# The halo tokens' latent sums: sixteen more columns beside the last pair of heads, in place of products of their own

## The chip, the cores and the metric

One Trainium2 chip, all 8 of its NeuronCores. Every core runs the same program on its own 128 of the 1024 tokens; there is no exchange between cores. The metric is the device time of one execution in microseconds, which is that of the slowest core. TensorE is the matrix engine, VectorE and ScalarE work elementwise on its results, GpSimd helps, SyncE issues the DMAs.

## The reference

One decoder layer in f32. What matters here is the latent attention (MLA) and what joins it:

```python
h = rms_norm(x, g_pre_mix)
z = h @ w_in                      # q, k, v, gate of the retention; c_q, c_kv, k_pe of the MLA
y_ret = silu(g_r) * group_norm(retention_chunkwise(q_r, k_r, v_r))
kv = rms_norm(c_kv, g_kv_a) @ w_ukv        # per head: 64 columns for keys, 64 for values
pr = softmax(causal(q_m @ k_m.T * scale))  # 8 heads
y_mla = pr @ v_m
x = x + rms_norm(concat([y_ret, y_mla]) @ w_o, g_post_mix)
u = causal_depthwise_conv(rms_norm(x, g_pre_ffn) @ w_up)   # width 3
```

The convolution of width 3 looks two tokens back. So a core needs x after the attention for its own 128 tokens and for the 2 before them, which are called the halo.

## The kernel before

**Tiles.** A core holds 130 columns (`OWN`): 2 halo tokens and its 128 own ones. It works over a window of 1024 slots (`SEQ`), 8 tiles of 128 (`TILES`). It keeps the latents (c_kv after its norm, 128 wide) instead of keys and values: the attention of head n is probabilities times latents, and only then comes the product with the value half of `w_ukv` ("value products", L1817).

**Precision.** Where f32 would be slow on TensorE, an operand is split in a high part (fp32r) and a low part, which is the f32 value minus the high part. `PASSES` is high x high, high x low, low x high: three fast products for one. A plain f32 product shows as two records in the profile. ScalarE writes the high part of the transposed probabilities (`copy_probs`, L929), VectorE the low part (L1304), both from PSUM banks 4 and 5.

**The attention's loop.** For n = 0 to 8, TensorE runs `score(n)`, then work of the retention, then `attend` of a pair of heads (two heads side by side are 256 columns), then `turn_probs(n - 2)`, which transposes probabilities. n = 8 (`HEADS`) is the halo: 8 heads x 2 tokens make 16 rows of scores, and 16 columns per tile after the transpose. They had a tile of their own, `halo_T`, in plain f32, and products of their own, `attend_halo` (L1758 to L1763), which write 16 columns of bank 6 when the last pair's result has been copied out of it.

**Order behind the loop.** The order is written out by hand in `tensor_program`. `add_retained(half, blocks)` adds the retention's half of the output product (`add_mix`, L1772) for some of the 8 output blocks: two f32 products, four records, for each block. It has no link to the attention and is used to fill in. The order is: half 1 of blocks 0 to 2, `turn_probs(8)`, `attend(3)`, blocks 3 and 4, `attend_halo`, block 5, the value products, blocks 6 and 7. Then TensorE waits for the four `y_mla` copies (ScalarE L967, VectorE L1331) and adds the attention's half for all blocks, 64 records, which finish the units of `w_o` one by one.

**Waits.** `attend(pair)` waits for `pT_lo`, the count of low parts, and for `av_copied`. The value products wait for `av_copied` 5: ScalarE's `copy_av` brings bank 6 to `o_lat` after each pair (L936) and after the halo (L939). Each engine works its list in order.

**Weights.** SyncE's queue brings units of 512 KB into a ring of 15 slots. A unit is fetched as soon as TensorE has counted off the unit that held its slot (`unit_done`, L589).

Of the kernel before, what the change touches and what calls it, by code (L numbers as in the profile page):

```python
# [19 lines left out]
P = 128  # L20
# [3 lines left out]
SEQ = 1024  # L24
PLE_DIM = 256
HEADS = 8
# [17 lines left out]
TILES = SEQ // P  # L44
KD = D_MODEL // P
KQ = Q_RANK // P
KE = PLE_DIM // P
PAIRS = HEADS // 2
FF_TILES = D_FF // P
HALO = 2  # L50
OWN_TOKENS = SEQ // CORES
OWN = HALO + OWN_TOKENS
# [20 lines left out]
PAD_ROWS = 3 * ROPE_DIM  # L73

SEQ_MASK = 2 * P

F32 = mybir.dt.float32
F32R = mybir.dt.float32r
I32 = mybir.dt.int32
ALU = mybir.AluOpType  # L80
ACT = mybir.ActivationFunctionType
# [152 lines left out]
def place(nc, ctx, io):  # L234

    m = Keep()
# [5 lines left out]
    def sem(name):  # L242
        return ctx.enter_context(nc.semaphore(name))
# [55 lines left out]
    def late(name, cols, dt=F32):  # L299
        first = taken[0]  # L300
        taken[0] += -(-cols // 8) * 8
        assert taken[0] <= limit[0], (name, taken[0], limit[0])
        return nc.alloc_sbuf_tensor_at(name, [P, cols], dt, offset=room_base + 4 * first)[:, :]
# [48 lines left out]
    m.qp_raw, m.qp_cos, m.qp_sin, m.qp = (cols(n, 2) for n in ("qp_raw", "qp_cos", "qp_sin", "qp"))  # L352
    m.qp_hi = cols("qp_hi", 2, F32R)
    at_start(first)
    m.prob_T = [late(f"probs_T{i}", 2 * SEQ, F32R).rearrange("p (t z n) -> p t z n", t=TILES, z=2) for i in range(2)]
    m.halo_T = late("halo_probs_T", TILES * HEADS * HALO).rearrange("p (t n) -> p t n", t=TILES)

    lat_hi = turned("lat_hi", 3 * SEQ, TILES * KV_RANK, F32R)
    lat_lo = nc.alloc_sbuf_tensor_at("lat_lo", [P, TILES * KV_RANK], F32R, offset=rows_base + 4 * 6 * RET_WIDTH)[:, :]
# [34 lines left out]
    s = m.s = Keep()  # L394
# [80 lines left out]
    s.prob_turned = sem("prob_turned")  # L475
    s.pT_hi = sem("pT_hi")
    s.pT_lo = sem("pT_lo")
    s.pT_halo = sem("pT_halo")
    s.lat_part_hi = sem("lat_part_hi")
    s.lat_part_lo = sem("lat_part_lo")  # L480
    s.av_done = sem("av_done")
# [268 lines left out]
def scalar_program(act, m):  # L750
    s, ps = m.s, m.ps
# [129 lines left out]
    gain = m.gains[:, G_KV:G_KV + 1]  # L881
# [39 lines left out]
    def copy_probs(n):  # L921

        act.wait_ge(s.prob_turned, n + 1)
        if n % 2 == 0 and 2 <= n < HEADS:
            act.wait_ge(s.av_done, n // 2)
        for c in range(2):
            src, tiles = ps[:, 4 + c, :].rearrange("p (t n) -> p t n", t=4), slice(4 * c, 4 * c + 4)
            if n < HEADS:
                act.activation(m.prob_T[0][:, tiles, n % 2, :], src, ACT.Copy).then_inc(s.pT_hi, 1)  # L929
            else:  # L930
                act.activation(m.halo_T[:, tiles, :], src[:, :, 0:HEADS * HALO], ACT.Copy).then_inc(s.pT_halo, 1)

    def copy_av(pair):
        act.wait_ge(s.av_done, pair + 1)
        if pair < PAIRS:
            act.activation(m.o_lat[:, 2 * pair:2 * pair + 2, HALO:OWN], ps[:, 6, 0:2 * P].rearrange("p (z n) -> p z n", z=2), ACT.Identity,  # L936
                           scale=gain).then_inc(s.av_copied, 1)
        else:
            act.activation(m.o_lat[:, :, 0:HALO], ps[:, 6, 0:HEADS * HALO].rearrange("p (h n) -> p h n", h=HEADS), ACT.Identity,  # L939
                           scale=gain).then_inc(s.av_copied, 1)  # L940


# [1 line left out]
    late = {2: [gather_halo], 4: [lambda: copy_o(0)], 6: [lambda: square_o(0), lambda: square_o(1)]}  # L944
# [16 lines left out]
            step()  # L961

    copy_av(PAIRS - 1)
    copy_av(PAIRS)
    for pair in range(0, PAIRS, 2):
        act.wait_ge(s.uv_done, pair + 1)
        act.activation(m.mix[:, PAIRS + pair, :], ps[:, 4 + pair, 0:OWN], ACT.Copy).then_inc(s.y_mla, 1)  # L967
# [4 lines left out]
    for k in range(KD):  # L972
        i = k // 2
# [79 lines left out]
def vector_program(dve, m):  # L1053
    s, ps = m.s, m.ps
# [13 lines left out]
    a, whole = m.angle, m.whole  # L1068
# [163 lines left out]
    gain = m.gains[:, G_KV:G_KV + 1]  # L1232
# [67 lines left out]
    def copy_probs(n):  # L1300
        for c in range(2):
            src, tiles = ps[:, 4 + c, :].rearrange("p (t n) -> p t n", t=4), slice(4 * c, 4 * c + 4)
            dve.wait_ge(s.pT_hi, 2 * n + c + 1)
            dve.tensor_tensor(m.prob_T[1][:, tiles, n % 2, :], src, m.prob_T[0][:, tiles, n % 2, :].bitcast(F32), ALU.subtract).then_inc(s.pT_lo, 1)  # L1304

    first = {3: [lambda: mask_sT(2)]}
    early = {1: [lambda: mask_sT(0)], 2: [lambda: mask_sT(1)],
             6: [lambda: centre_o(0), lambda: centre_o(1)], 7: [lambda: variance(1)]}
    late = {2: [gather_halo], 3: [lambda: mask_sT(3)],
            7: [refine_o, lambda: gate_o(0)], 8: [lambda: gate_o(1)]}  # L1310
    for n in range(HEADS + 2):
        if n == 1:
            top(n)
        if 1 <= n <= HEADS + 1:
            invert(n - 1)
        if n == HEADS - 1:
            variance(0)
        for step in first.get(n, []):
            step()
        if n <= HEADS and n != 1:  # L1320
            top(n)
        for step in early.get(n, []):
            step()
        if 0 <= n - 2 < HEADS:
            copy_probs(n - 2)
        for step in late.get(n, []):
            step()
# [6 lines left out]
    for i in range(QUARTERS):  # L1334
        dve.wait_ge(s.mix_sq, i + 1)
        for z in range(2):
            b = 2 * i + z
# [135 lines left out]
def tensor_program(pe, m):  # L1473
    s, ps = m.s, m.ps
# [150 lines left out]
    for u, pairs, banks in ((U_UQ, PAIRS, (0, 5)), (U_UQ + 1, 2, (1,))):  # L1625
# [3 lines left out]
        for r in range(pairs):  # L1629
            for k in range(KQ):  # L1630
                last = pe.matmul(ps[:, banks[r // 2], (r % 2) * OWN:(r % 2 + 1) * OWN], w[:, k, r, :], m.cq[:, k, :], start=(k == 0),  # L1631
                                 stop=(k == KQ - 1))
# [59 lines left out]
    for pair in range(PAIRS):  # L1692
        for z in range(2):
            rows = slice(z * NOPE, (z + 1) * NOPE)
            last = pe.matmul(ps[:, QL_BANKS[2 * (pair // 2) + z], (pair % 2) * OWN:(pair % 2 + 1) * OWN], uk[rows, pair * P:(pair + 1) * P],
                             m.qn[rows, pair, :], start=True, stop=True)
# [35 lines left out]
    def turn_probs(n):  # L1732
        rows = P if n < HEADS else HEADS * HALO
        pe.wait_ge(s.prob_ready, n + 1)
        for t in range(TILES):

            if n >= 1 and t % 4 == 0:
                pe.wait_ge(s.pT_lo, 2 * n - 1 + t // 4)
            last = pe.transpose(ps[:, 4 + t // 4, (t % 4) * P:(t % 4) * P + rows], m.prob[0:rows, n % 3, t * P:(t + 1) * P],  # L1739
                                m.ident[0:rows, 0:rows])  # L1740
        last.then_inc(s.prob_turned, 1)

    def attend(pair):

        pe.wait_ge(s.pT_lo, 4 * pair + 4)
        if pair == 0:

            pe.wait_ge(s.sT_ready, 8)
            pe.wait_ge(s.lat_part_lo, 1)
        else:  # L1750
            pe.wait_ge(s.av_copied, pair)
        for t in range(TILES):
            for a, b in PASSES:
                last = pe.matmul(ps[:, 6, 0:2 * P], m.lat_parts[a][:, t, :], m.prob_T[b][:, t, :, :], start=(t == 0 and a + b == 0),  # L1754
                                 stop=(t == TILES - 1 and a == 1))
        last.then_inc(s.av_done, 1)

    def attend_halo():  # L1758
        pe.wait_ge(s.pT_halo, 2)
        pe.wait_ge(s.av_copied, PAIRS)  # L1760
        for t in range(TILES):
            last = pe.matmul(ps[:, 6, 0:HEADS * HALO], m.lat[:, t, :], m.halo_T[:, t, :], start=(t == 0), stop=(t == TILES - 1))
        last.then_inc(s.av_done, 1)  # L1763

    retention = {1: [lambda: score_slots(0)], 2: [lambda: score_slots(1)], 3: [lambda: score_slots(2), lambda: score_slots(3)],
# [9 lines left out]
    def add_retained(half, blocks):  # L1775
        pe.wait_ge(s.y_ret, half + 1)
        for b in blocks:
            for k in range(2 * half, 2 * half + 2):
                add_mix(b, k)
# [24 lines left out]
    add_retained(0, range(KD // 2, KD))  # L1804
    add_retained(1, range(0, 3))
    turn_probs(HEADS)
    attend(PAIRS - 1)
    add_retained(1, range(3, 5))
    attend_halo()
    add_retained(1, range(5, 6))  # L1810

    uv = take(U_UV)
    pe.wait_ge(s.av_copied, PAIRS + 1)
    for pair in range(PAIRS):
# [1 line left out]
            rows, cols = slice(z * NOPE, (z + 1) * NOPE), slice(pair * P + z * NOPE, pair * P + (z + 1) * NOPE)  # L1816
            last = pe.matmul(ps[rows, 4 + pair, 0:OWN], uv[:, cols], m.o_lat[:, 2 * pair + z, :], start=True, stop=True)  # L1817
        last.then_inc(s.uv_done, 1) if pair < PAIRS - 1 else last.then_inc(s.unit_done, 1)

    add_retained(1, range(6, KD))  # L1820


    pe.wait_ge(s.y_mla, PAIRS)
    for b in range(KD):
        for k in range(PAIRS, KD):
            last = add_mix(b, k)
# [220 lines left out]
```

## Time and profile before

| | us |
|---|---|
| median of 2 runs | 355.98 (355.62 to 356.34) |
| the profiled execution | 355.5 |
| its span on the slowest core (core 6) | 353.7 |
| spans of the 8 cores | 350.6 to 353.7 |
| TensorE busy (core 6) | 340.7, 96% |
| VectorE busy | 214.3, 61% |
| ScalarE busy | 156.4, 44% |

The span runs from the first to the last instruction of a core; the time of an execution also holds what lies around it. A busy TensorE is not TensorE at its peak, since its products are pipelined and their records overlap: the pace is read from the distance between starts. The page has the shares, the chain of waits says what released what, and the timelines give single instructions.

### The profile page before, as it was taken

The page shows a single profiled execution, that of the slowest core. Times are in us where ns is not written, and L with a number is a line of the kernel's source. Part 1 is how long each engine was busy: PE and PEld are TensorE (multiplying, and loading weights), DVE is VectorE, ACT ScalarE, POOL GpSimd, SP SyncE. Part 2 cuts the span into 40 slices and gives each one's busy share as a digit, 9 for nine tenths or more (in the row PEclk, how much of TensorE's full clock was granted, in tenths as well). Part 3 has the DMA queues.
Part 4 walks back from the last instruction along what each step waited for, and adds up shares of the span by engine and source line. Part 5 has one row for each costly group of instructions (what it writes and reads, how often), then busy time and mean ns, then how long its engine had stood idle before and what let it go on. Part 6 is the DMA issues. An engine that isn't in the chain of part 4 may idle for free.

```text
span 353.7 us, 7414 instructions; the slowest of 8 cores (350.6 to 353.7 us)
## 1 busy us (share of the span) xinstructions
PE 340.7 (96%) x2422; PEld 310.7 (88%) x2422; DVE 214.3 (61%) x471; ACT 156.4 (44%) x326; POOL 68.2 (19%) x105
## 2 busy tenths in 40 slices
PE   7989999999999999999999999999999999999992
PEld 6978889999999999878879997999999999998792
DVE  0599893546403336874677036488876667876864
ACT  4564731432402234754564124555544344554633
POOL 2232675505414260031212000000000000000003
PEclk9999999999999999999999999999999999999788
DMA  7998899133000399960000089999999999993001
GB/s 185 310 316 276 287 296 322 50 118 121 2 0 0 113 315 319 326 196 2 0 4 2 5 293 287 326 283 287 335 303 325 322 320 320 325 315 127 2 1 59
DMA packets 20061, 68.92 MB, mean 195 GB/s; under 512 B 2228, under 2 KB 3640, under 8 KB 20024
## 3 DMA queue, kind: packets, MB, share of 16 engines
q1 hardware_dynamic: 19448, 67.58, 60.0%
q10 hardware_dynamic: 576, 0.87, 0.9%
q8 instruction: 20, 0.33, 0.4%
q14 instruction: 17, 0.14, 0.2%
HBM read 67.92 MB, written 0.52 MB: 194 GB/s over the span
## 4 chain that ended last, share of the span: by engine, by line
PE 81%; DVE 6%; issue 5%; DMA 3%; ACT 2%; SPq 1%; DVEq 0%; POOLq 0%; POOL 0%; ACTq 0%
PE banks L1573 27%; PE banks L1490 22%; PE banks L1865 7%; PE banks L1772 4%; PE banks L1898 4%; PE banks L1754 3%; DMA w_raw<-in_w_kvl 3%; PE banks L1729 3%; PE banks L1739 2%; PE banks L1547 1%; PE banks L1723 1%; PE banks L1843 1%; PE banks L1631 1%; DVE rope_cos L1097 1%; DVE part L1379 1%
## 5 line engine op out<-in xcount | busy, mean ns | idle before, releaser
L1573 PEld LDWEIGHTS banks<-h_own,unit_slot 128*128 128x128 f32 x864 | 100.8, 190 | 2.1 <-issue 0.4
L1573 PE MATMUL banks<-h_own,unit_slot 128*128 128x130 f32 x864 | 101.9, 275 | 0.1
L1490 PE MATMUL banks<-w_kvl,x_part 128*128 128x336 f32 (+1 forms) x504 | 93.0, 343 | 2.4 <-DVE w_kvl L1060 1.6
L1490 PEld LDWEIGHTS banks<-w_kvl,x_part 128*128 128x128 f32 x504 | 82.8, 188 | 11.3 <-issue 3.6
L1004 ACT ACTIVATE conv_acc<-up_normed,gains 128x128 f32<-128x128 f32 x44 | 19.4, 487 | 27.7 <-DVE up_normed L1375 27.6
L1865 PE MATMUL banks<-part,ffn_inner 128*128 128x512 f32 x88 | 27.8, 405 | 0.0
L1388 DVE SCALAR_TENSOR_TENSOR conv_acc<-up_normed,gains,conv_acc 128x128 f32<-128x128 f32 x88 | 25.1, 346 | 2.2 <-ACT conv_acc L1004 2.1
L1119 DVE SCALAR_TENSOR_TENSOR rope_products<-banks,rstd_x,rope_cos 128x512 f32<-128x512 f32 x8 | 6.0, 750 | 33.5 <-PE banks L1490 33.0
L788 ACT ACTIVATE lat_raw<-banks,rstd_x 128x160 f32<-128x160 f32 x8 | 3.1, 393 | 52.0 <-PE banks L1490 52.0
L739 POOL TENSOR_TENSOR rstd_row<-total_row,neghalf 128x1 f32<-128x1 f32 x2 | 1.1, 552 | 113.5 <-DVE total_row L1423 113.5
L1060 DVE SCALAR_TENSOR_TENSOR w_kvl<-w_raw,w_kvl 128x592 fp32r<-128x592 f32 x16 | 14.1, 893 | 12.0 <-ACT w_kvl L757 12.0
L730 POOL TENSOR_SCALAR probs<-probs,inverse 128x1024 f32<-128x1024 f32 (+1 forms) x9 | 10.1, 1123 | 53.1 <-DVE inverse L1298 53.1
L995 ACT ACTIVATE part<-unit_slot 128x1024 fp32r<-128x1024 f32 x18 | 18.5, 1043 | 0.1
L1865 PEld LDWEIGHTS banks<-part,ffn_inner 128*128 128x128 f32 x88 | 15.9, 188 | 2.7
L1011 ACT ACTIVATE gelu<-conv_acc 128x128 f32<-128x128 f32 x22 | 6.8, 310 | 22.6 <-DVE conv_acc L1388 22.6
L1865 PE MATMUL banks<-part_rows,ffn_inner 128*128 128x512 f32 x44 | 16.1, 407 | 0.0
L1375 DVE TENSOR_TENSOR up_normed<-banks,norm_own 128x260 f32<-128x260 f32 x22 | 9.4, 426 | 10.8 <-PE banks L1573 10.6
L1379 DVE TENSOR_TENSOR part<-unit_slot,part 128x1024 fp32r<-128x1024 f32 x13 | 15.7, 1218 | 0.0
L1304 DVE TENSOR_TENSOR probs_T<-banks,probs_T 128x512 fp32r<-128x512 f32 x16 | 10.3, 684 | 9.0 <-ACT probs_T L929 9.0
L1772 PE MATMUL banks<-mix,unit_slot 128*128 128x130 f32 x128 | 15.3, 276 | 0.0
L1772 PEld LDWEIGHTS banks<-mix,unit_slot 128*128 128x128 f32 x128 | 14.7, 190 | 0.2 <-issue 0.2
L1379 DVE TENSOR_TENSOR part<-unit_slot,part_rows 128x1024 fp32r<-128x1024 f32 x12 | 14.6, 1216 | 0.0
(229 smaller groups left out, 557.8 us busy)
## 6 DMA issues: line engine op xcount, KB each, us to landing
unit_slot<-in_units SPq DMA_DIRECT2D x98, 512.0 KB, 7.6
w_raw<-in_w_kvl SPq DMA_DIRECT2D x7, 596.0 KB, 11.7
x_row<-in_x_rows SPq DMA_DIRECT2D x8, 512.0 KB, 7.2
x_raw<-in_x_turned SPq DMA_DIRECT2D x6, 512.0 KB, 4.6
row_gains<-in_row_gains SPq DMA_DIRECT2D x2, 512.0 KB
mask_raw<-in_masks SPq DMA_DIRECT2D x1, 640.0 KB, 4.1
consts<-in_consts SPq DMA_DIRECT2D x1, 582.0 KB, 10.7
x_own<-in_x_own SPq DMA_DIRECT2D x1, 520.0 KB, 9.3
```

The lines of the kernel that those rows point to most:

```text
L995: act.activation(m.parts[0][i % PARTS], m.slots[u % RING], ACT.Copy).then_inc(s.part_hi, 1)
L1004: act.activation(m.acc[:, j % 2, i, :], m.up[:, j % 2, i, HALO:OWN], ACT.Identity, scale=m.gains[:, C_TAP2 + c:C_TAP2 + c + 1], bias=m.gai ...
L1060: dve.scalar_tensor_tensor(m.w[1][:, k, cols], m.w_raw[:, k, cols], m.w_in[:, k, 0:1], m.w[0][:, k, cols].bitcast(F32), ALU.mult, ALU.subt ...
L1379: dve.tensor_tensor(m.parts[1][i % PARTS], m.slots[MOVING[i] % RING], m.parts[0][i % PARTS].bitcast(F32), ALU.subtract).then_inc(s.part_lo, 1)
L1388: return dve.scalar_tensor_tensor(acc, z[:, i, HALO - back:OWN - back], m.gains[:, tap + c:tap + c + 1], acc, ALU.mult, ALU.add)
L1490: last = pe.matmul(out, m.x[xi][t][:, k, :], m.w[wi][:, k, a:b], start=(k == 0 and xi + wi == 0), stop=(k == KD - 1 and (xi, wi) == end))
L1573: last = pe.matmul(out, w[:, k, :], acts[:, k, :], start=(k == 0), stop=(k == KD - 1))
L1729: last = pe.matmul(out, lat[a], m.lat_T[b][:, cols], start=False, stop=(a == 1))
L1754: last = pe.matmul(ps[:, 6, 0:2 * P], m.lat_parts[a][:, t, :], m.prob_T[b][:, t, :, :], start=(t == 0 and a + b == 0), stop=(t == TILES - ...
L1772: return pe.matmul(ps[:, MIX_BANKS[b // 2], (b % 2) * OWN:(b % 2 + 1) * OWN], w[:, k * P:(k + 1) * P], m.mix[:, k, :], start=(k == 0 and b ...
L1865: last = pe.matmul(ps[:, 4 + c, :], m.f[a][:, j % F_SLOTS, :], column_half(m.parts[b][j % PARTS], c), start=(j == 0 and a + b == 0), stop= ...
L1898: return pe.matmul(ps[:, 4 + q, 0:COLS], m.x2_T[a][:, k, :], column_block(m.parts[b][(FF_TILES + k) % PARTS], q), start=False, stop=(k == ...
```

## The change

The halo's 16 columns get room beside each tile's 256 columns of a pair, in both parts: `all_T` has 272 columns (`WIDE`) per tile, of which `prob_T` is the first 256 and `halo_T` the last 16. The halo's probabilities are now split like the others: ScalarE writes the high part and counts it in `pT_hi`, and VectorE has two subtractions of 128x64 more, counted in `pT_lo`. `attend` of the last pair takes all 272 columns and so waits for two more low parts; `attend_halo` is gone. ScalarE copies the halo's 16 columns right behind the last pair's 256. TensorE's order behind `turn_probs(8)` is now: blocks 3 to 5, `attend(3)`, blocks 6 and 7, the value products, and at once the attention's half.

```diff
+WIDE = 2 * P + HEADS * HALO
@@ place
-    m.prob_T = [late(f"probs_T{i}", 2 * SEQ, F32R).rearrange("p (t z n) -> p t z n", t=TILES, z=2) for i in range(2)]
-    m.halo_T = late("halo_probs_T", TILES * HEADS * HALO).rearrange("p (t n) -> p t n", t=TILES)
+    m.all_T = [late(f"probs_T{i}", TILES * WIDE, F32R).rearrange("p (t n) -> p t n", t=TILES) for i in range(2)]
+    m.prob_T = [part[:, :, 0:2 * P].rearrange("p t (z n) -> p t z n", z=2) for part in m.all_T]
+    m.halo_T = [part[:, :, 2 * P:WIDE] for part in m.all_T]
@@ scalar_program, copy_probs and copy_av
-                act.activation(m.halo_T[:, tiles, :], src[:, :, 0:HEADS * HALO], ACT.Copy).then_inc(s.pT_halo, 1)
+                act.activation(m.halo_T[0][:, tiles, :], src[:, :, 0:HEADS * HALO], ACT.Copy).then_inc(s.pT_hi, 1)
...
+        if pair == PAIRS - 1:
+            act.activation(m.o_lat[:, :, 0:HALO], ps[:, 6, 2 * P:WIDE].rearrange("p (h n) -> p h n", h=HEADS), ACT.Identity,
                            scale=gain).then_inc(s.av_copied, 1)
...
     copy_av(PAIRS - 1)
-    copy_av(PAIRS)
@@ vector_program, copy_probs
+            else:
+                dve.tensor_tensor(m.halo_T[1][:, tiles, :], src[:, :, 0:HEADS * HALO], m.halo_T[0][:, tiles, :].bitcast(F32),
+                                  ALU.subtract).then_inc(s.pT_lo, 1)
...
-        if 0 <= n - 2 < HEADS:
+        if 0 <= n - 2 <= HEADS:
             copy_probs(n - 2)
@@ tensor_program, attend
-        pe.wait_ge(s.pT_lo, 4 * pair + 4)
+        width = WIDE if pair == PAIRS - 1 else 2 * P
+        pe.wait_ge(s.pT_lo, 4 * pair + 4 + (2 if pair == PAIRS - 1 else 0))
...
-                last = pe.matmul(ps[:, 6, 0:2 * P], m.lat_parts[a][:, t, :], m.prob_T[b][:, t, :, :], start=(t == 0 and a + b == 0),
+                last = pe.matmul(ps[:, 6, 0:width], m.lat_parts[a][:, t, :], m.all_T[b][:, t, 0:width], start=(t == 0 and a + b == 0),
                                  stop=(t == TILES - 1 and a == 1))
         last.then_inc(s.av_done, 1)
-
-    def attend_halo():
-        pe.wait_ge(s.pT_halo, 2)
-        pe.wait_ge(s.av_copied, PAIRS)
-        for t in range(TILES):
-            last = pe.matmul(ps[:, 6, 0:HEADS * HALO], m.lat[:, t, :], m.halo_T[:, t, :], start=(t == 0), stop=(t == TILES - 1))
-        last.then_inc(s.av_done, 1)
...
     turn_probs(HEADS)
+    add_retained(1, range(3, 6))
     attend(PAIRS - 1)
-    add_retained(1, range(3, 5))
-    attend_halo()
-    add_retained(1, range(5, 6))
+    add_retained(1, range(6, KD))
...
-    add_retained(1, range(6, KD))
```

## Rows read from the trace of the kernel before

**Rows 1.** The page: busy us, share, instructions; shares of the chain that ended last
```profile
PE 340.7 (96%) x2422; PEld 310.7 (88%) x2422; DVE 214.3 (61%) x471; ACT 156.4 (44%) x326; POOL 68.2 (19%) x105
...
PE 81%; DVE 6%; issue 5%; DMA 3%; ACT 2%; SPq 1%; DVEq 0%; POOLq 0%; POOL 0%; ACTq 0%
```

**Rows 2.** The chain in order of time, core 6: start us, us, what
```profile
36.95 13.11 PE banks L1490 x72
...
202.18 8.25 PE banks L1772 x72
```

**Rows 3.** Timeline of TensorE, 194.8 to 204 us: start us, us, engine, line
```profile
194.80 0.51 PE L1754 MATMUL banks<-probs_T,lat_hi 128*128 128x256 f32 x2
...
195.26 0.40 PE L1754 MATMUL banks<-probs_T,lat_hi 128*128 128x256 f32 x2
...
197.39 0.40 PE L1754 MATMUL banks<-probs_T,lat_hi 128*128 128x256 f32 x2
197.63 0.28 PE L1754 MATMUL banks<-probs_T,lat_lo 128*128 128x256 f32 x1
197.75 1.06 PE L1772 MATMUL banks<-mix,unit_slot 128*128 128x130 f32 x8
198.64 1.91 PE L1762 MATMUL banks<-halo_probs_T,lat_rows 128*128 128x16 f32 x16
200.40 0.69 PE L1772 MATMUL banks<-mix,unit_slot 128*128 128x130 f32 x4
201.07 1.11 PE L1817 MATMUL banks<-o_lat,unit_slot 128*64 128x130 f32 x16
202.11 2.06 PE L1772 MATMUL banks<-mix,unit_slot 128*128 128x130 f32 x16
```

**Rows 4.** Timeline of ScalarE in the same stretch
```profile
194.97 0.34 ACT L931 ACTIVATE halo_probs_T<-banks 128x64 f32<-128x64 f32 x2 [2.65 <-PE banks L1739]
198.01 0.47 ACT L936 ACTIVATE o_lat<-banks,gains 128x256 f32<-128x256 f32 x1 [2.70 <-PE banks L1754]
200.65 0.28 ACT L939 ACTIVATE o_lat<-banks,gains 128x16 f32<-128x16 f32 x1 [2.17 <-PE banks L1762]
```

**Rows 5.** The line of ScalarE's halo copies: ns min/median/max, first and last start
```profile
L931 ACT ACTIVATE halo_probs_T<-banks x2: 218/220/223, 195.0 to 195.1; 128x64 f32<-128x64 f32 x2
```

**Rows 6.** Timeline of VectorE in the same stretch
```profile
201.84 0.29 DVE L1331 COPY mix<-banks 128x130 f32<-128x130 f32 x1 [8.62 <-PE banks L1817]
202.29 0.29 DVE L1331 COPY mix<-banks 128x130 f32<-128x130 f32 x1 [0.15 <-PE banks L1817]
```

**Rows 7.** Timeline, 153 to 158 us: the smallest elementwise operation of VectorE
```profile
157.67 0.17 DVE L1251 CAST q_lat_halo<-q_lat 128x16 fp32r<-128x16 f32 x1
```

**Rows 8.** Waits of SyncE's DMA queue: us in total, times, longest
```profile
SPq L589 <- PE banks L1817: 52.1, 1, 52.1
```

**Rows 9.** Stretches of 2 us, core 6: busy us by engine, granted clock (PEclk)
```profile
150.00:152.00 2.00, 1.34 (x12) 1.05 (x9) 1.89 (x4) 1.73 (x3) 0.56 (x1) 1.00 0.99 348
...
334.00:336.00 2.00, 2.00 (x11) 2.00 (x10) 0.94 (x1) 2.00 (x4) 0.00 (x0) 0.50 0.00 0
```

**Rows 10.** The chain in the tail, core 6
```profile
330.53 0.41 PE banks L1894 x2
...
350.66 0.79 DVE out_rows L1469 x2
```

**Rows 11.** The chain in the tail, core 7
```profile
331.59 0.41 PE banks L1894 x2
...
350.17 0.79 DVE out_rows L1469 x2
```

**Rows 12.** The chain in the tail, core 5
```profile
330.40 0.41 PE banks L1894 x2
...
348.30 0.79 DVE out_rows L1469 x2
```

**Rows 13.** Spans of the cores: us, mean granted clock
```profile
core 7: 353.4 us, clock 0.986
```

More of the change, by code:

```diff
@@ L477, in place @@
     s.pT_lo = sem("pT_lo")
-    s.pT_halo = sem("pT_halo")
     s.lat_part_hi = sem("lat_part_hi")
@@ L930, in copy_probs @@
             else:
-                act.activation(m.halo_T[:, tiles, :], src[:, :, 0:HEADS * HALO], ACT.Copy).then_inc(s.pT_halo, 1)
+                act.activation(m.halo_T[0][:, tiles, :], src[:, :, 0:HEADS * HALO], ACT.Copy).then_inc(s.pT_hi, 1)
     def copy_av(pair):
         act.wait_ge(s.av_done, pair + 1)
[L935 to L939, printed above, removed]
+        act.activation(m.o_lat[:, 2 * pair:2 * pair + 2, HALO:OWN], ps[:, 6, 0:2 * P].rearrange("p (z n) -> p z n", z=2), ACT.Identity,
+                       scale=gain).then_inc(s.av_copied, 1)
+        if pair == PAIRS - 1:
+            act.activation(m.o_lat[:, :, 0:HALO], ps[:, 6, 2 * P:WIDE].rearrange("p (h n) -> p h n", h=HEADS), ACT.Identity,
                            scale=gain).then_inc(s.av_copied, 1)
@@ L1303, in copy_probs @@
             dve.wait_ge(s.pT_hi, 2 * n + c + 1)
-            dve.tensor_tensor(m.prob_T[1][:, tiles, n % 2, :], src, m.prob_T[0][:, tiles, n % 2, :].bitcast(F32), ALU.subtract).then_inc(s.pT_lo, 1)
+            if n < HEADS:
+                dve.tensor_tensor(m.prob_T[1][:, tiles, n % 2, :], src, m.prob_T[0][:, tiles, n % 2, :].bitcast(F32),
+                                  ALU.subtract).then_inc(s.pT_lo, 1)
+            else:
+                dve.tensor_tensor(m.halo_T[1][:, tiles, :], src[:, :, 0:HEADS * HALO], m.halo_T[0][:, tiles, :].bitcast(F32),
+                                  ALU.subtract).then_inc(s.pT_lo, 1)
     first = {3: [lambda: mask_sT(2)]}
@@ L1310, in vector_program @@
             7: [refine_o, lambda: gate_o(0)], 8: [lambda: gate_o(1)]}
-    for n in range(HEADS + 2):
+    for n in range(HEADS + 3):
         if n == 1:
```

## The prediction

> **What bounds the kernel now.** I read the page's busy shares and shares of the chain first: TensorE is busy 96% of the span and carries 81% of the chain of work that ended last [rows 1]. No other engine comes near, so a change counts only by what it does to TensorE's order of work, and only where TensorE is what the rest waits for. Next I read the chain in order of time around the lines of the diff: from 36.95 us on it stays on TensorE through the attention, and after the value products it shows 72 output products in one piece of 8.25 us [rows 2]. So nothing but TensorE's own list, and the waits in it, sets the time between 194 and 210 us. Then I took TensorE's timeline for that stretch to get the pace of each kind of product [rows 3], and ScalarE's and VectorE's timelines for what TensorE waits for [rows 4, 6]. Last I read the tail and the spans of the cores, since the time is that of the slowest core.
>
> All starts below are starts of TensorE records. A 128x128 by 256 product of `attend` follows the one before every 118 ns: 18 of them between 195.26 and 197.39 [rows 3]. An f32 output product (`add_mix` issues two records for each) comes every 111 ns (8 between 197.75 and 198.64), and the halo's products of 16 columns come every 110 ns (16 between 198.64 and 200.40). So a product of 16 columns costs as much as one of 130: its columns are not what it pays for.
>
> **Removed.** `attend_halo` issues 8 f32 products, 16 records: 16 x 0.110 = 1.76 us, all on the path [rows 3]. The Trainium skill (TensorE: Matmul & The Clock Gate, Back-to-back issue gap) lists about 60 cycles of 2.4 GHz, 25 ns, for a product of up to 64 columns, which speaks against the change: the sixteen would be worth 0.40 us. The rows give 110 ns each, and they decide; the rule is among the rivals below with its own price.
>
> **Added on TensorE.** The 24 products of the last pair grow from 256 to 272 columns. No row has 272. The lower bound is no cost at all. Above lie the input projection's products: 72 in 13.11 us, 182 ns each, at (512 + 336 + 336)/3 = 395 columns on average [rows 2]. At that price each the 24 would add 24 x 0.064 = 1.5 us. On the line through both rows a column costs (182 - 118)/(395 - 256) = 0.46 ns, so 16 columns cost 7.4 ns and the 24 products 0.18 us. I take that, since 272 is close to the 256 row.
>
> **Added on VectorE.** Two subtractions of 128x64. Nearest rows are a 128x16 operation at 0.17 us and a 128x130 one at 0.29 us [rows 6, 7]. ScalarE's two halo copies end at 194.97 + 0.34 = 195.31 [rows 4] and stay as they are but for their type. The last subtraction then starts near 195.42 and ends by 195.71 at most; TensorE can use it 0.14 us later (copy `L939` ends at 200.93, the value products start at 201.07 [rows 3, 4]), so by 195.85. The new wait of `attend(PAIRS - 1)` on that is hidden by the three output blocks 3 to 5, which now stand ahead of it: 12 records x 0.1117 = 1.34 us, to 196.14. VectorE has nothing else to do there (its next operation came at 201.84), so nothing queues behind the new ones. With no blocks ahead TensorE would stand idle for about 1.05 us, 194.80 to 195.85.
>
> **Moved.** Blocks 6 and 7 (8 records, 0.89 us) go from behind the value products to ahead of them. Today they cover the copies of the value products' results into `mix`: the last of those ends at 202.29 + 0.29 = 202.58 [rows 6], and TensorE, at 202.11 + 0.89 = 203.00, never waits for it. With them gone TensorE is through the value products 1.04 us after their start and the last copy can be used 202.58 + 0.14 - 201.07 = 1.65 us after it. A new stall of 0.61 us opens there. No DMA is issued by the moved blocks, and their weights lie in the ring: SyncE's queue had fetched nothing for 52.1 us when the value products freed the next slot [rows 8].
>
> **The order worked through**, from the start of the last pair at 194.80:
> - Output blocks 3 to 5 first: 194.80 + 1.34 = 196.14.
> - The first two records of the pair last 0.51 us together, any later two 0.40 [rows 3]: a start costs 0.11, which I keep. Then 23 steps of 0.1256 us: the last product starts at 199.14 and ends 0.29 later, 199.43.
> - ScalarE starts 0.10 after the end (198.01 against 197.63 + 0.28), copies 256 columns in 0.47, and 16 columns in 0.28. The two overlap by 0.10, as the halo's two copies of 0.22 take 0.34 [rows 4, 5]: done at 200.18, value products 0.14 later, 200.32.
> - TensorE itself would be ready at 196.14 + 0.11 + 24 x 0.1256 + 0.89 = 200.15. So it waits 0.17 us, where today it waits 201.07 - (200.40 + 4 x 0.1117) = 0.22 us.
> - First product of the attention's half of the output: 200.32 + 1.65 = 201.97, against 203.00 today.
>
> The gain is 1.03 us. As a sum: -1.76 removed, +0.18 wider products, -0.05 at the old wait, +0.61 at the new one, -1.02; the rest is rounding. In short, the change saves 1.6 us of work and gives 0.6 back because one cover is used twice over.
>
> **Does it reach the end?** Behind this stretch TensorE stays the chain up to the tail, and the weight stream isn't in the way: its queue waited 52.1 us for the value products to free a slot [rows 8], and that slot now comes free 0.8 us earlier.
>
> The end of the slowest core is the uncertain part. In the tail TensorE waits for VectorE and the granted clock then falls to 0.50, i.e. 1.2 GHz, on core 6 [rows 9]. From the first turn of the tail to the last output, core 6 took 350.66 - 330.53 = 20.13 us, core 7 took 18.58 and core 5 took 17.90 [rows 10 to 12]. Taking core 5 as undisturbed, slow clock costs core 6 2.2 us and core 7 0.7 us. Without it the slowest core would be core 7, at 353.4 - 0.7 = 352.7 us [rows 13]; with core 6's loss on core 7, 354.9. The profiled execution took 355.5 for a span of 353.7, so 1.8 lie around it: 354.5 to 356.7 as the clock falls, and the median of 355.98 lies inside. The change moves every core's tail, so which core is hit may change.
>
> **Prediction.** Against the profiled execution 355.5 - 1.03 = 354.5; against the median 355.98, which lies 0.5 above it, 354.95, given as 354.9. With the tail's spread, 354.5 and 356.7 less 1.03: 353.5 to 355.7.
>
> **Rivals.**
> 1. *The clock falls in the new gap* (the other side). The 0.61 us stall right behind the 0.17 us one drops the clock as the tail does. For: in the tail it falls where TensorE waits for VectorE. Against: it kept 1.00 between 150 and 152 us, where TensorE was busy 1.34 of 2 us and so stood still for as long as the new gap [rows 9]. At core 6's price of 2.2 us: 355.98 - 1.03 + 2.2 = 357.1. It decides from 1.03 us lost on the slowest core. Chance 0.05.
> 2. *The wide products or the halo's subtractions cost more.* At half the way to the 182 ns row, +0.6: 355.5; at the row, 356.2. Against: 272 is nearest to 256. Chance 0.08.
> 3. *Nothing arrives*: the gain is spent in waits I don't see behind 203 us, or the clock lottery of the tail takes all of it; 356.0. For: the tail's spread is twice the gain. Against: the chain is unbroken up to there. Chance 0.07.
> 4. *The sixteen removed products were nearly free*: their own work is small, as 16 of 130 columns is an eighth (0.22 us of the 1.76), and the rest is a wait that passes to whatever stands there. Then -0.22 + 0.18 - 0.05 + 0.61 = +0.52: 356.5. Against: 16 starts 110 ns apart with nothing else in them [rows 3]. Chance 0.01. The skill's 25 ns above would bring a case like it, at -0.40 in place of -0.22, 356.3.
>
> The forecast has 0.78; 0.01 is left for a gain well beyond the removed work.
>
> **Numbers.** 8 in 10 between 353.7 and 356.3: the likeliest case with its tail and most of rivals 2 to 4. 2% is 7.1 us, about what a measurement of this kernel can tell from no change; no case reaches it. Faster by over 2%: 0.01; within 2%: 0.97; slower: 0.02.
>
> **What the profile would show.** Right: no 16-column products; 24 of 272 columns about 126 ns apart; no wait of TensorE ahead of them; 0.1 to 0.2 us before the value products and about 0.6 us behind them, ended by VectorE's copy; the first attention-half product some 1.03 us earlier in its distance from the last head's transposes. Wrong: products over 135 ns apart, a wait for the halo's subtraction, a stall behind the value products of over 0.8 us or none, or a granted clock under 1.00 between 195 and 212 us.

## The result, and the profile after

| | before | after |
|---|---|---|
| median | 356.17 us (33 executions) | 354.74 us (34 executions) |
| ratio | | 0.996, 95% interval 0.995 to 0.9971 |
| predicted | | 354.9 (353.7 to 356.3), same |

Executions in which one die ran at a lower clock (two before, one after) are left out of the ratio. The kernel is 1.4 us faster, with an interval from 1.0 to 1.8 us. Within 2% that counts as the same, as forecast. The profiled execution took 354.92 us; its slowest core is core 2, with a span of 353.4 us.

The page of the kernel after, against [rows 1] (busy us and instructions, shares of the chain):

```profile
PE 340.2 (96%) x2406; PEld 309.9 (88%) x2406; DVE 215.5 (61%) x473; ACT 156.3 (44%) x326; POOL 68.3 (19%) x105
...
PE 81%; DVE 5%; issue 4%; DMA 4%; ACT 2%; SPq 2%; DVEq 0%; POOLq 0%; POOL 0%; ACTq 0%
```

Sixteen records fewer on TensorE and two more on VectorE, as the diff says. Nothing else of the page tells of a gain of 1 us: it has to be read from the stretch. TensorE's timeline there, core 2, against [rows 3]. `attend` is L1760 now, `add_mix` L1771, the value products L1815, the transposes L1744:

```profile
194.88 0.66 PE L1744 MATMUL banks<-consts,probs 16*128 16x16 f32 x8
195.47 1.61 PE L1771 MATMUL banks<-mix,unit_slot 128*128 128x130 f32 x12
196.84 0.50 PE L1760 MATMUL banks<-probs_T,lat_hi 128*128 128x272 f32 x2
197.17 0.29 PE L1760 MATMUL banks<-probs_T,lat_lo 128*128 128x272 f32 x1
197.30 0.41 PE L1760 MATMUL banks<-probs_T,lat_hi 128*128 128x272 f32 x2
...
199.55 0.41 PE L1760 MATMUL banks<-probs_T,lat_hi 128*128 128x272 f32 x2
199.79 0.29 PE L1760 MATMUL banks<-probs_T,lat_lo 128*128 128x272 f32 x1
199.92 1.05 PE L1771 MATMUL banks<-mix,unit_slot 128*128 128x130 f32 x8
200.96 1.11 PE L1815 MATMUL banks<-o_lat,unit_slot 128*64 128x130 f32 x16
202.73 1.47 PE L1771 MATMUL banks<-mix,unit_slot 128*128 128x130 f32 x11 [0.66 <-DVE mix L1336]
```

The products of 16 columns are gone. The 24 wide ones run 18 in 2.25 us (197.30 to 199.55), 125 ns each. At the end stands the new wait, 0.66 us, ended by VectorE's copy.

ScalarE and VectorE in the same stretch, against [rows 4, 6]:

```profile
195.64 0.34 ACT L933 ACTIVATE probs_T<-banks 128x64 fp32r<-128x64 f32 x2 [2.64 <-PE banks L1744]
200.18 0.48 ACT L937 ACTIVATE o_lat<-banks,gains 128x256 f32<-128x256 f32 x1 [4.20 <-PE banks L1760]
200.55 0.27 ACT L940 ACTIVATE o_lat<-banks,gains 128x16 f32<-128x16 f32 x1
```

```profile
195.96 0.35 DVE L1308 TENSOR_TENSOR probs_T<-banks,probs_T 128x64 fp32r<-128x64 f32 x2 [2.07 <-ACT probs_T L933]
201.74 0.29 DVE L1336 COPY mix<-banks 128x130 f32<-128x130 f32 x1 [5.42 <-PE banks L1815]
202.18 0.29 DVE L1336 COPY mix<-banks 128x130 f32<-128x130 f32 x1
```

VectorE's halo subtractions end at 196.31, half a microsecond before TensorE gets to the last pair at 196.84. The last lines of the chain, core 2, show what the new wait consists of (start us, us, what):

```profile
200.97 1.11 PE banks L1815 x16
202.09 0.03 issue
202.11 0.02 DVEq L1335
202.13 0.04 issue
202.18 0.30 DVE mix L1336
202.48 0.25 issue
202.73 7.40 PE banks L1771 x64
```

VectorE's copy of the last pair, and then 0.25 us between its end and TensorE's first record.

Times from the first halo transpose (194.20 before, 194.88 after), in us:

| up to | before | predicted | after |
|---|---|---|---|
| the last pair | 0.60 | 1.94 | 1.96 |
| value products | 6.87 | 6.12 | 6.08 |
| attention's half of the output | 8.80 | 7.77 | 7.85 |
| products of the last inputs (L1843, now L1839) | 17.42 | | 16.40 |

The last row is the measure for the experiments below. I call it S. These are its lines, before (core 6) and after (core 2):

```profile
211.62 1.95 PE L1843 MATMUL banks<-unit_slot,p_own 128*128 128x512 f32 x4
...
211.28 1.90 PE L1839 MATMUL banks<-unit_slot,p_own 128*128 128x512 f32 x4
```

S was read from every core's own timeline: before it is 17.41 or 17.42 on all 8 cores, after it is 16.40 or 16.41 on seven and 16.44 on one. From there to the tail's first transpose every core of both kernels takes 118.9 us. So 1.0 us is what the change gives in TensorE's work, on every core, and nothing gives it back before the tail. Of this, 0.95 us stand up to the attention's half; the other 0.07 come behind it, where the prediction has no term.

### The profile page after: what moved, and what is told of

It reads as the page before. It is cut to its first block, busy times and chain, and to the rows that moved or that the text cites. A ratio compares the mean times of both kernels' runs of the same rounds, so it can differ in the third digit from the quotient of the medians.

```text
span 353.4 us, 7382 instructions; the slowest of 8 cores (351.2 to 353.4 us)
## 1 busy us (share of the span) xinstructions
PE 340.2 (96%) x2406; PEld 309.9 (88%) x2406; DVE 215.5 (61%) x473; ACT 156.3 (44%) x326; POOL 68.3 (19%) x105
## 4 chain that ended last, share of the span: by engine, by line
PE 81%; DVE 5%; issue 4%; DMA 4%; ACT 2%; SPq 2%; DVEq 0%; POOLq 0%; POOL 0%; ACTq 0%
PE banks L1578 27%; PE banks L1495 22%; PE banks L1861 7%; PE banks L1771 4%; DMA w_raw<-in_w_kvl 4%; PE banks L1894 3%; PE banks L1760 3%; PE banks L1734 3%; PE banks L1744 2%; PE banks L1552 1%; PE banks L1728 1%; SPq L603 1%; PE banks L1839 1%; PE banks L1636 1%; SPq L597 1%
## 5 line engine op out<-in xcount | busy, mean ns | idle before, releaser
L1495 PE MATMUL banks<-w_kvl,x_part 128*128 128x336 f32 (+1 forms) x504 | 94.5, 347 | 1.9 <-ACT w_kvl L759 1.4
L1495 PEld LDWEIGHTS banks<-w_kvl,x_part 128*128 128x128 f32 x504 | 84.2, 191 | 10.8 <-issue 3.0
L1004 ACT ACTIVATE conv_acc<-up_normed,gains 128x128 f32<-128x128 f32 x44 | 19.3, 487 | 25.7 <-DVE up_normed L1380 25.5
L1771 PE MATMUL banks<-mix,unit_slot 128*128 128x130 f32 x128 | 15.3, 276 | 0.7 <-DVE mix L1336 0.7
L1771 PEld LDWEIGHTS banks<-mix,unit_slot 128*128 128x128 f32 x128 | 14.7, 190 | 0.9 <-issue 0.9
```

Source lines behind the costliest of these rows:

```text
L1004: act.activation(m.acc[:, j % 2, i, :], m.up[:, j % 2, i, HALO:OWN], ACT.Identity, scale=m.gains[:, C_TAP2 + c:C_TAP2 + c + 1], bias=m.gai ...
L1495: last = pe.matmul(out, m.x[xi][t][:, k, :], m.w[wi][:, k, a:b], start=(k == 0 and xi + wi == 0), stop=(k == KD - 1 and (xi, wi) == end))
L1771: return pe.matmul(ps[:, MIX_BANKS[b // 2], (b % 2) * OWN:(b % 2 + 1) * OWN], w[:, k * P:(k + 1) * P], m.mix[:, k, :], start=(k == 0 and b ...
```

## The experiments

Two theories stood against each other. Mine: the gain is the sixteen products' 1.76 us, and 0.6 us of it goes back to a wait, because filling blocks were moved away. The rival: the gain comes from the new order of the blocks, or the tail's clock makes it. "Mean span" below is the mean over the 8 cores of all executions that the ratio compares; the ratio goes by the slowest core.

**The order alone.** The kernel before, with the order of the kernel after:

```diff
+    add_retained(1, range(3, 6))
     attend(PAIRS - 1)
-    add_retained(1, range(3, 5))
+    add_retained(1, range(6, KD))
     attend_halo()
-    add_retained(1, range(5, 6))
...
-    add_retained(1, range(6, KD))
```

> The kernel before (halo with its own sixteen f32 product records, 256-column products for the last pair) with only the order of the kernel after: blocks 3 to 5, last pair, blocks 6 and 7, the halo's products, value products, and at once the attention's half. Theory (the gain is the removed products, and the order costs): the halo's records start right behind blocks 6 and 7, 1.76 us; a wait of about 0.67 us ahead of the value products with nothing in it; about 0.7 us behind them. From the first halo transpose to the first product of the attention's half about 10.0 us, against 8.80 before and 7.85 after: 1.2 us slower than before. Rival (the gain comes from the order of the output blocks, the sixteen were hidden): about 1 us faster than before, like the kernel after.

Measured: 1.007 of before (1.0047 to 1.0094), 2.5 us slower. S is 18.53 us on five cores, 1.1 above before: the two waits are there, as on core 6:

```profile
203.46 1.11 PE L1817 MATMUL banks<-o_lat,unit_slot 128*64 128x130 f32 x16 [0.52 <-ACT o_lat L939]
205.22 8.00 PE L1772 MATMUL banks<-mix,unit_slot 128*128 128x130 f32 x56 [0.66 <-DVE mix L1331]
```

The rival is out: the order alone costs. But the time went up by twice the expected amount, and on three cores S is 20.0, 20.2 and 21.5. The stretches of core 1 (busy us by engine, then the granted clock) show why:

```profile
202.00:204.00 2.00, 1.48 (x17) 1.41 (x18) 0.00 (x0) 0.56 (x2) 0.00 (x0) 0.83 0.00 0
204.00:206.00 2.00, 1.34 (x10) 0.97 (x7) 0.59 (x2) 0.28 (x1) 0.00 (x0) 0.50 0.18 20
206.00:208.00 2.00, 2.00 (x12) 2.00 (x11) 0.00 (x0) 0.00 (x0) 0.00 (x0) 0.50 0.66 234
208.00:210.00 2.00, 2.00 (x11) 2.00 (x11) 0.16 (x1) 0.39 (x1) 0.00 (x0) 0.50 0.45 47
```

The granted clock went to 0.50, 1.2 GHz, for some 6 us on this core, though TensorE was fully busy for most of them: 11 or 12 records in 2 us in place of 19 or 20. It was still 1.00 while the halo's products ran (200.59 to 202.5) and in the first wait; it fell at about 203.4, during the value products. On cores 6 and 7 it fell later, in or right behind the second wait, and for about 3 us. That is what my first rival had named, in another kernel; whether the waits alone bring it about is tried further down. The tail adds to the 2.5 us: on 5 of the 8 profiled cores it had the longest of its three lengths, which are given below.

**The blocks as before, with the wide products.**

```diff
     turn_probs(HEADS)
-    add_retained(1, range(3, 6))
     attend(PAIRS - 1)
-    add_retained(1, range(6, KD))
+    add_retained(1, range(3, 6))
...
+    add_retained(1, range(6, KD))
```

(the last line behind the value products)

> The kernel after with the blocks as before: the last pair directly behind the halo's transposes, blocks 3 to 5 behind it, value products, blocks 6 and 7 behind those. Theory: TensorE stands for about 1.0 us ahead of the last pair until VectorE's halo subtraction is done, then no wait ahead of the value products and none behind them. The stretch from the first halo transpose to the attention's half takes 0.59 + 1.0 + 3.08 + 1.34 + 1.04 + 0.89 = 7.94 us, against 7.85 after: the wait only changes its place, about 0.1 us slower than after and 0.9 faster than before. Rival (the new wait on the halo's low parts is short, or hidden by the transposes): the stretch takes 6.9 us and the kernel is 1 us faster than after.

Measured: 0.9961 (0.9946 to 0.9975), mean span 0.89 us below before; S 16.73 on the core below. The wait for the halo's low parts is real when nothing stands ahead of it:

```profile
196.95 0.49 PE L1760 MATMUL banks<-probs_T,lat_hi 128*128 128x272 f32 x2 [1.03 <-DVE probs_T L1308]
```

S is 0.33 above after, where I had expected 0.1 for the stretch. Two short times were missing from my sum. The pair starts 1.69 us behind the first transpose, in place of 1.59. And the value products start 0.09 us behind the end of block 5 (200.03 + 12 x 0.112 against 201.46), although ScalarE's copies had been done for 0.4 us. The waits behind are gone, and the 1.03 us are there in full.

**Blocks 6 and 7 back behind the value products.** Blocks 3 to 5 stay ahead of the last pair.

```diff
-    add_retained(1, range(6, KD))
 
     uv = take(U_UV)
...
+    add_retained(1, range(6, KD))
```

> The kernel after with blocks 6 and 7 behind the value products as before, blocks 3 to 5 ahead of the last pair. Theory: the wait behind the value products (0.66 us) goes, the one ahead of them grows from 0.15 to 1.04 us, the stretch takes 8.01 us against 7.85: 0.16 us slower than after. Rival (the moved blocks cost 0.66 us for nothing, since ScalarE's copies were covered anyway): 0.66 us faster than after.

Measured: 0.9956 (0.9939 to 0.9972); S 16.60, 0.2 above after, as expected. TensorE's timeline:

```profile
201.10 1.11 PE L1814 MATMUL banks<-o_lat,unit_slot 128*64 128x130 f32 x16 [0.88 <-ACT o_lat L940]
202.14 4.07 PE L1771 MATMUL banks<-mix,unit_slot 128*128 128x130 f32 x34
```

The wait of 0.66 us behind is gone, and one of 0.88 us ahead has come in its place. So the two blocks cover one wait or the other, and their new place is 0.2 us better than the old one.

**Every wait covered.** There are more filling blocks than these: blocks 0 to 2 stand ahead of the halo's transposes, which could start earlier.

```diff
-    add_retained(1, range(0, 3))
+    add_retained(1, range(0, 1))
     turn_probs(HEADS)
-    add_retained(1, range(3, 6))
+    add_retained(1, range(1, 3))
+    add_mix(3, 2)
     attend(PAIRS - 1)
-    add_retained(1, range(6, KD))
+    add_mix(3, 3)
+    add_retained(1, range(4, 6))
...
+    add_retained(1, range(6, KD))
```

> The kernel after with the filling blocks spread over all four places: block 0 ahead of the halo's transposes (blocks 1 and 2 moved from there), blocks 1, 2 and half of 3 ahead of the last pair, the other half, 4 and 5 behind it, 6 and 7 behind the value products. Theory: the transposes start 0.89 us earlier and every one of the three waits is covered, so the stretch still takes 7.84 us: 0.85 us faster than after, 1.8 faster than before. Rival (the transposes then wait for VectorE's low parts of the last head, done only just by then, or the tail's clock decides the time): the transposes lose what was gained and the kernel is as fast as after.

Measured: 0.9917 (0.9891 to 0.9943), 3.0 us below before; mean span 2.16 us below. The chain of its slowest core:

```profile
191.83 2.24 PE banks L1771 x20
194.07 0.59 PE banks L1744 x8
194.67 1.31 PE banks L1771 x10
195.98 3.03 PE banks L1760 x24
199.01 1.12 PE banks L1771 x10
200.13 1.04 PE banks L1817 x16
201.17 8.25 PE banks L1771 x72
209.42 0.22 PE banks L1830 x2
```

No piece of another engine stands in it. The transposes come 0.89 us earlier and S is 16.5 to 16.6. From the first output products behind the second last head's transposes (the 16 records ahead of the last head's) to the products of the last inputs, cores 1 to 3 took 23.55 us before, 22.54 after and 21.80 here, and no other core differs by over 0.04. So this kernel has 1.75 us of TensorE's path less than before and 0.74 less than after.

**The kernel before against itself.** Nothing is edited.

> The kernel before, unchanged, timed against itself: what two equal kernels differ by, and how its tail and its cores' spans fall in other executions. All readings of this case: ratio 1.000; from the first halo transpose to the products of the last inputs 17.4 us on every core, and a tail that is 17.0 us where the granted clock stays up, 17.8 or 19.3 where it falls. If the kernel after gained more than its 1.0 us of TensorE's work by a better tail, the tails of 17.0 should be rarer here than there.

Measured: ratio 1.0 (0.9981 to 1.0018), mean span 352.21 against 352.22 us. S is 17.41 or 17.42 on all cores. The tail, from its first transpose to the start of the first output row, is 17.0 us on one core, 17.7 on four and 19.2 on three.

**The price of the width.** The kernel leaves out the halo's latent sums; ScalarE copies 16 other columns in their place.

```diff
...
-        width = WIDE if pair == PAIRS - 1 else 2 * P
+        width = 2 * P
```

> The kernel after with the last pair's products at 256 columns in place of 272; the halo's latent sums are left out (ScalarE copies 16 other columns in their place), all waits and copies are kept. Theory (0.46 ns a column): products 118 ns apart in place of 125, the stretch 0.17 us shorter, the time 0.2 us below after and too little to see. Rival (the wide products are dear): the products go from 125 to well under 118 ns or the stretch by over 0.5 us.

Measured: S 16.24 or 16.25 on all cores, 0.16 below after; 0.9945 of before (0.9922 to 0.9968), mean span 1.16 us below before, which is what 17.42 less 16.25 gives. From its timeline:

```profile
198.38 0.40 PE L1760 MATMUL banks<-probs_T,lat_hi 128*128 128x256 f32 x2
...
200.51 0.40 PE L1760 MATMUL banks<-probs_T,lat_hi 128*128 128x256 f32 x2
```

18 products in 2.13 us, 118 ns each, against 125 at 272 columns. The 16 columns cost 0.16 us in all (0.18 predicted).

**Two gaps close together.** All five blocks ahead of the last pair:

```diff
-    add_retained(1, range(3, 6))
+    add_retained(1, range(3, KD))
     attend(PAIRS - 1)
-    add_retained(1, range(6, KD))
```

> The kernel after with all five blocks 3 to 7 ahead of the last pair, nothing between it and the value products and nothing behind those. Theory of the gaps alone: a wait of 1.04 us ahead of the value products and one of 0.66 us behind, 0.89 us slower than after wherever the granted clock stays at 1.00. Rival (what the kernel with its own halo products showed on three of eight cores): two gaps close together drop the granted clock to 0.50 on some cores, the stretch there is 1.5 to 3 us longer still, and the time is 2 us or more above after. If no core falls although TensorE stands 1.7 us in 3, the gaps are not what dropped it there.

Measured: 0.9988 of before (0.9973 to 1.0003). S is 17.3 on all 8 cores, 0.9 above after, the theory's number. The granted clock of the slowest core's stretches:

```profile
200.00:202.00 2.00, 1.12 (x16) 0.92 (x16) 0.00 (x0) 0.71 (x3) 0.00 (x0) 1.00 0.00 0
202.00:204.00 2.00, 1.34 (x17) 1.13 (x13) 0.59 (x2) 0.49 (x2) 0.00 (x0) 1.00 0.22 37
204.00:206.00 2.00, 2.00 (x20) 2.00 (x19) 0.23 (x1) 0.39 (x1) 0.00 (x0) 1.00 0.61 225
```

TensorE stands still for longer than in the kernel with the order alone (0.88 and 0.66 us, against 0.52 and 0.66), and no core's clock falls. So these waits by themselves don't drop it. What the kernel with the order alone has besides is the run of 16-column products ahead of its two waits; whether they do it alone or together with the waits, this pair of runs can't tell.

**The waits of the kernel before covered.** Half of block 6 goes ahead of the value products, the halo's own products stay.

```diff
     add_retained(1, range(5, 6))
+    add_mix(6, 2)
...
-    add_retained(1, range(6, KD))
+    add_mix(6, 3)
+    add_retained(1, range(7, KD))
```

> The kernel before with its own halo products, one of the two products of block 6 moved from behind the value products to ahead of them, so that every wait is covered. Theory: its wait of 0.22 us goes and none opens behind the value products (1.71 us of work against 1.65 to 1.77 needed): 0.1 to 0.2 us faster than before. Against it the kernel with the spread blocks should be 1.6 us faster, the whole work that the change removes. Rival (the order was worth more than that, and the spread kernel's gain is the order's): over 0.5 us faster than before.

Measured: 0.9997 (0.9977 to 1.0016); S 17.40, 0.02 below before. The timeline of its slowest core:

```profile
201.11 0.92 PE L1772 MATMUL banks<-mix,unit_slot 128*128 128x130 f32 x6
201.96 1.11 PE L1818 MATMUL banks<-o_lat,unit_slot 128*64 128x130 f32 x16
```

Six records from 201.11 take until 201.78 at 0.111 us each, ScalarE's copy is done at 201.64, and the value products start at 201.96 all the same. So the 0.22 us that I had called a wait in the kernel before was for the most part not covered by work: 0.18 of it is left. No wait of TensorE that filling blocks could cover is left here, and nothing was gained. The spread kernel's 1.75 us are therefore not the order's: 1.6 are the removed products less the wider ones, and most of the rest is that its value products start 0.09 us behind the block ahead of them (198.85 + 10 x 0.112 against 200.06), where the kernel before has 0.22.

**The sixteen, twice.** The kernel before, which issues them a second time.

```diff
-        for t in range(TILES):
+        for t in list(range(TILES)) * 2:
```

> The kernel before with the halo's sixteen product records issued twice over (the second eight products write the same sums again), all else as it was. Theory (each record costs 110 ns on the path, nothing is hidden): the stretch from the first halo transpose to the last inputs' products grows from 17.42 to 19.18 us on every core and the mean span of the cores by 1.76 us. Rival (a product of 16 columns is nearly free and the first sixteen stood on a wait): under 0.5 us. Second rival (a run of such products drops the granted clock as it did with gaps around it): 19.18 on some cores and 1.5 us or more above that on others.

> The kernel before with the halo's sixteen product records issued twice over, again, if possible on a chip whose granted clock is 1.00 outside the tail. Theory (110 ns a record and no more): 19.18 us from the first halo transpose to the last inputs' products on every core. Rival (as on the chip of the first time, a run of 32 such products drops the granted clock to 0.50 with no idle time near it): 20.7 to 22.8 us, and a mean span 3 us above before.

Measured on one chip both times. In the profiles from this chip the granted clock lay at 0.81 to 0.86 from about 220 us on, and the times of the kernel before are near 375 us there too. The first time gave a ratio of 1.013 (1.0099 to 1.0162), some 5 us slower, and a mean span 3.4 us above before; the second gave no ratio. On 2 of the 16 profiled cores the granted clock did not go to 0.50 in this stretch. On one of them it stayed at 1.00, and the chain reads

```profile
198.71 3.54 PE banks L1762 x32
202.25 0.54 PE banks L1772 x4
202.79 1.08 PE banks L1817 x16
```

3.54 us for 32 records, 111 ns each: no record is free, and none waits. S is 19.27 there, 1.85 above before (1.76 expected); on the other it is 19.63, with the clock at 0.81 for a part. On the 14 others S is 20.7 to 23.1, and the clock went to 0.50. Core 4 of the second one:

```profile
200.00:202.00 2.00, 2.00 (x19) 2.00 (x19) 0.00 (x0) 0.00 (x0) 0.00 (x0) 0.93 0.00 0
202.00:204.00 2.00, 2.00 (x10) 2.00 (x11) 0.00 (x0) 0.28 (x1) 0.00 (x0) 0.50 0.00 0
204.00:206.00 2.00, 2.00 (x19) 1.76 (x17) 0.29 (x1) 0.28 (x1) 0.00 (x0) 0.50 0.00 0
206.00:208.00 2.00, 2.00 (x11) 1.68 (x8) 0.29 (x1) 0.28 (x1) 0.00 (x0) 0.50 0.22 37
```

TensorE is busy all the time, and the clock falls to 0.50 during the run of the halo's products, which began at 198.97. The second time, ten core spans of its executions kept a mean clock above 0.96: 354.9 us on average, against 352.4 for 68 such spans of before, 2.5 us for 1.76 us of work. The 352.4 are what the kernel before takes on the other chips too (352.2 and 352.4), so its sixteen products did not draw such falls on this chip either.

**After and spread once more**, on that same chip.

> The kernel after, timed beside the others on one chip. Theory: 1.0 us of TensorE's work is all there is, so the mean span of the cores falls by 1.0 us against before. Rival (the change gains 1.4 us, the tail being better for it): the mean span falls by 1.3 us or more.

> The kernel with the filling blocks spread over all four places, once more, beside the kernel after on one chip. Theory: 0.75 us below after and 1.75 below before in the mean span of the cores. Rival (its first ratio, 0.9917, was more than chance): 2.5 us or more below before in the mean span.

Measured: after 0.9986 of before (0.9968 to 1.0004), mean span 1.15 us below; spread 0.9976 (0.9954 to 0.9999), mean span 1.62 below. The executions scatter so that the 1.15 us are good to 0.3 and the 1.62 to 0.35. That turns down the rival of 2.5 us for spread. It does not turn down the one of 1.3 us for after, which lies as near to 1.15 as the theory's 1.0. The clock of this chip disturbs the stretch too: S was 16.4 to 16.7 for after. Nor does it settle by how much the spread kernel beats after: 0.74 us in the timelines, 0.5 in these mean spans.

## Why the prediction was right, point by point

- *Removed, 1.76 us.* Right: 111 ns a record where they are doubled and the clock stays up. The spread kernel bears it out, with 1.75 us of path less; that this is nearly 1.76 is chance, as the wider products take 0.16 off and the shorter start of the value products brings about as much. The 25 ns that the Trainium skill (TensorE: Matmul & The Clock Gate, Back-to-back issue gap) lists for so few columns, as the gap of an isolated product, is not what this stretch shows: its sixteen would be 0.40 us, and the spread kernel could not have come out 1.75 shorter.
- *Wider products, +0.18.* 0.16 measured with and without the 16 columns, 125 ns against 118.
- *VectorE's two subtractions hidden by three blocks.* Right: done at 196.31, needed at 196.84. Without the blocks the wait is 1.03 us in the records, 1.09 from start to start as I had counted it (1.05 predicted).
- *The old wait ahead of the value products, -0.05.* Its size was right (0.15 us left, from 0.22), its name wasn't: covering it with work in the kernel before gained 0.02 us. For the most part it is a time that a sum may carry along but not spend. What it consists of stays open: between the block ahead and the value products lie 0.18 us where ScalarE's copy was done 0.14 us before TensorE had finished the block, and 0.09 us where it had been done for 0.2 or 0.4 us (spread, old order).
- *The new wait, +0.61.* This term was mis-sized. I had counted it from start to start: 1.65 us from the first value product to the first product of the attention's half, less 1.04. Measured are 1.77 (200.96 to 202.73), so 0.73 us, of which the records show 0.66 as idle. The miss of 0.12 is the time from the end of a copy to TensorE's next record. I took 0.14 us for it, from the start of the value products behind ScalarE; the chain shows 0.25 us behind VectorE's copy. The weights differ too, 64 columns there and 128x128 here. The value products were 0.04 us earlier than forecast, so the attention's half came at 7.85 us in place of 7.77.
- *Reaches the end.* 118.9 us from the last inputs to the tail in both kernels. The tail takes three lengths in the profiles on the chips that ran at 1.00 ahead of it, about 17.0, 17.8 and 19.3 us, longer where the clock is down for longer, and they fall on other cores each time. My readings of cores 5, 7 and 6 are these three, each 0.9 us longer as they go to a later output row [rows 10 to 12].
- *The rivals.* The clock did not fall in the gap of the kernel after: it is 1.00 through this stretch on all 8 cores. Neither the wide products nor the subtractions cost more. The gain arrived.
- *The number.* That 354.74 lies so near to 354.9 is in part luck. The kernel before came out 0.2 us above the 355.98 that I started from, and the gain 0.4 us above my 1.0; the first takes away half of the second.

What stays open is the size at the slowest core: 1.4 us measured (1.0 to 1.8) for 1.0 us of work, and more than the work's worth in other pairs too. Mean spans stay nearer to the timelines: 0.89 against 0.69 for the old order, 1.15 against 1.0 for after, 2.16 (6 executions) and 1.62 against 1.75 for spread. A long tail of about 19.2 us or more came on 6 of 24 profiled cores in the kernels with the halo's own products in the old order, and on 6 of 48 in those with the wide ones (or, in the price of the width, without any). That would favour the kernels without the halo's own products, and so would the 5 of 8 cores of the kernel with the order alone, but the counts are too small to show it.

## What to carry to other kernels

An f32 product record with few columns costs its full interval here, 110 ns at 16 columns as at 130: let such columns ride with a product that is issued anyway, at under 7 ns for 16 columns. When filling work is moved, write down all waits that it could cover and give each just its length; here one block order gave back 0.6 us of 1.6, and spreading the blocks over four places got it back. And a stretch of such narrow products was a risk beyond its length here: with twice as many of them, or with waits behind them, the clock fell on some or most cores.

## What the runs showed of the hardware

- The granted clock fell to 0.50 (1.2 GHz) during or behind runs of the 16-column f32 products: on 3 of 8 cores with 16 of them ahead of waits of 0.52 and 0.66 us, 1 to 2 us behind the run; on 14 of 16 with 32 and no such wait. It did not fall with 16 and one gap of about 0.2 us (24 cores), nor with waits of 0.88 and 0.66 us without such products (8 cores). Each fall cost 1.4 to 3.8 us of S. The runs with 32 are all from one chip, whose clock was also down elsewhere. Whether the columns or the kind of product bring it about wasn't tried.
- From the end of an elementwise operation to the first product that waited for it: 0.14 us behind ScalarE's copy to the value products (64 columns of weights), 0.25 behind VectorE's copy to the output products (128x128) and 0.24 behind its subtraction in the old order. Whether the engine or the weights make the difference is not shown, as both change together in these. Two 128x128 products of the kernel before that waited for ScalarE came 0.21 us (36.33 + 0.41 to 36.95) and 0.15 us (150.70 + 0.19 to 151.04) behind it.
- On one chip the clock of long dense stretches was 0.81, as in this row of the kernel after there (250 to 300 us, TensorE busy throughout):

```profile
250.00:300.00 50.00, 50.00 (x331) 47.87 (x330) 28.75 (x79) 18.36 (x34) 0.00 (x0) 0.81 0.87 271
```

The Trainium skill (TensorE: Matmul & The Clock Gate, Seeing it yourself) tells of a peak-current limit that takes a die with several busy cores to 13/16 of the clock, 0.81. The row agrees with that level. On the other chips all 8 cores ran the same dense kernels at 1.00 in these 50 us, so there the limit did not come, and the measurement decides.
